# Three closing units at the half-wise norms, and an interleaved start of the product behind the joint attention

**Trace summary.** The page is one execution under the profiler, slowest core; times in us unless marked ns, Lnnn a source line. Parts: engine busy times, 40 slices in busy tenths (PEclk is TensorE's granted clock), DMA queues, the critical chain, the costliest instruction groups (busy, mean ns, idle before and its releaser), DMA issues.

```text
span 2581.4 us, 37858 instructions
## 1 busy us (share of the span) xinstructions
PE 2519.9 (98%) x13134; PEld 2081.7 (81%) x13134; DVE 1580.2 (61%) x2525; ACT 1047.8 (41%) x1663; POOL 271.3 (11%) x187
## 2 busy tenths in 40 slices
PE   8999999999999999999999999999999999999997
PEld 6887788888887788888888866788888888888886
DVE  6763765656578866555575886655556765744445
ACT  5333622223357852222254277553223523622333
POOL 2320100000220010000031100400001302200003
PEclk9999999999999999999999999999999999999999
DMA  3221444444420034444442100244444343333222
GB/s 136 74 83 54 133 146 147 138 149 142 148 82 26 26 104 137 150 139 147 146 134 79 49 1 2 82 136 141 142 150 141 99 146 120 103 98 102 93 95 82
DMA packets 79340, 277.50 MB, mean 107 GB/s; under 512 B 8448, under 2 KB 11904, under 8 KB 78720
## 3 DMA queue, kind: packets, MB, share of 16 engines
q1 hardware_dynamic: 58560, 205.55, 24.3%
q10 hardware_dynamic: 20672, 70.51, 8.3%
HBM read 273.92 MB, written 2.10 MB: 107 GB/s over the span
## 4 chain that ended last, share of the span: by engine, by line
PE 87%; DVE 6%; ACT 4%; issue 1%; POOL 1%; DMA 1%; ACTq 0%; SPq 0%; DVEq 0%; POOLq 0%
PE banks L2459 67%; PE banks L2639 5%; PE banks L2503 2%; PE banks L3078 1%; PE banks L2952 1%; PE banks L2673 1%; PE banks L3020 1%; PE banks L2928 1%; PE banks L3049 1%; ACT attn_e L1291 1%; ACT norm_sq L1152 1%; PE banks L2913 1%; DVE w_lo L1415 1%; DVE attn_e L2324 1%; DVE nsa_e L1982 0%
## 5 line engine op out<-in xcount | busy, mean ns | idle before, releaser
L685 ACT ACTIVATE w_hi<-w_raw 128x1024 fp32r<-128x1024 f32 x362 | 381.3, 1053 | 641.0 <-PE banks L2459 532.1
L2459 PE MATMUL banks<-h_hi,w_hi 128*128 128x512 f32 x1536 | 602.3, 392 | 0.7 <-DVE w_lo L1415 0.7
L2459 PE MATMUL banks<-h_hi,w_lo 128*128 128x512 f32 x1536 | 597.9, 389 | 0.0
L2459 PE MATMUL banks<-h_lo,w_hi 128*128 128x512 f32 x1536 | 597.7, 389 | 0.0
L1415 DVE TENSOR_TENSOR w_lo<-w_raw,w_hi 128x1024 fp32r<-128x1024 f32 x362 | 453.5, 1253 | 97.7 <-ACT w_hi L685 81.8
L2459 PE MATMUL banks<-g_hi,w_hi 128*128 128x512 f32 (+1 forms) x1100 | 421.8, 383 | 1.6 <-DVE g_lo L2360 0.9
L2459 PE MATMUL banks<-g_hi,w_lo 128*128 128x512 f32 (+1 forms) x1100 | 419.5, 381 | 0.0
L2459 PE MATMUL banks<-g_lo,w_hi 128*128 128x512 f32 (+1 forms) x1100 | 419.5, 381 | 0.0
L2459 PEld LDWEIGHTS banks<-h_hi,w_hi 128*128 128x128 f32 x1536 | 288.4, 188 | 63.1 <-issue 1.7
L2459 PEld LDWEIGHTS banks<-h_lo,w_hi 128*128 128x128 f32 x1536 | 288.4, 188 | 60.7 <-issue 1.7
L2459 PEld LDWEIGHTS banks<-h_hi,w_lo 128*128 128x128 f32 x1536 | 288.3, 188 | 60.1
(11 more groups left out here) (445 smaller groups left out, 3461.6 us busy)
## 6 DMA issues: line engine op xcount, KB each, us to landing
w_raw<-weights SPq DMA_DIRECT2D x384, 512.0 KB, 3.3
ada_raw<-ada ACTq DMA_DIRECT2D x112, 512.0 KB, 3.3
nsa_bias<-nsa_bias ACTq DMA_DIRECT2D x6, 512.0 KB, 3.6
x<-x SPq DMA_DIRECT2D x4, 512.0 KB, 6.8
out<-x SPq DMA_DIRECT2D x8, 256.0 KB, 2.1
mix_cum<-ret_tab ACTq DMA_DIRECT2D x1, 1024.0 KB, 4.8
rows_c<-c_rows ACTq DMA_DIRECT2D x1, 1024.0 KB, 5.3
nsa_w<-cmp_w ACTq DMA_DIRECT2D x1, 1024.0 KB, 5.6
```

What stands on the lines that cost most here:

```text
L685: act.activation(w_hi[s][:], w_raw[s][:], ACT.Copy).then_inc(w_hi_done, 1)
L2459: mm = pe.matmul(bank, w[slot][:, k, :], m[:, k, :], start=(n == 0 and a == 0), stop=(n == kts - 1 and a == 2))
```

**Timings so far.**

| what | value |
|---|---|
| time, median of 3 runs | 2585.76 us (2582.86 to 2589.31) |
| the profiled execution's own time | 2583.25 us |
| its span | 2581.4 us |
| PE busy | 2519.9 us (98%) |
| DVE busy | 1580.2 us (61%) |
| ACT busy | 1047.8 us (41%) |
| POOL busy | 271.3 us (11%) |
| PE's share of the chain that ended last | 87% |

**Reference program.**

```python
def layer_norm(x, g, b):
    xf = x.astype(jnp.float32)
    mu = jnp.mean(xf, axis=-1, keepdims=True)
    var = jnp.mean(jnp.square(xf - mu), axis=-1, keepdims=True)
    return ((xf - mu) * lax.rsqrt(var + EPS) * g + b).astype(x.dtype)

# first block ends:  return rmsnorm(h, final_norm)
# second block, for layer l:
    h = modulate(x, sh1, sc1)
    y = mixer(h)            # l = 0: joint attention over context and tokens, concat([diff, gqa]) @ attn_w_out
                            # l = 1: conv_mixer, (gate_b * y) @ conv_w_out
    x = layer_norm(DEEPNORM_ALPHA * x + g1 * y, ln_g[l, 0], ln_b[l, 0])
    h = modulate(x, sh2, sc2)
    x = layer_norm(DEEPNORM_ALPHA * x + g2 * sq_relu_mlp(h, mlp_w1[l], mlp_w2[l]), ln_g[l, 1], ln_b[l, 1])
```

**Modification.** Three units instead of two are closed by halves at every norm, in other banks; the weights of the opening units get a slot of their own and are split at other places in the queues; GpSimd's sums and VectorE's steps are put in another order. At the end of the joint attention the heads' sums and logarithms move, the weights of out2's second unit are split earlier, and out2's first two units are interleaved by input tile. The diff, cut to its core (the waits' counts that follow from three units are left out):

```diff
@@ slots of split weights, banks of the closing units
+        W6, _ = place("opening_", ROW_SCALE_AT - 7 * 4 * D, [("w_hi", [P, KT, P], F32R), ("w_lo", [P, KT, P], F32R)])
+        w_hi.append(W6["w_hi"])
+        w_lo.append(W6["w_lo"])
+        OPENING = (5, 3)
...
+        CLOSING_SLOTS, CLOSING_BANKS = (1, 0, 2), ((1, 0, 7), (5, 6, 7))
@@ GpSimd
+            def half_norm(r):
+
+                centred_sums(r)
+                half_sums(r, 0, 0)
+                half_sums(r, 0, 1)
+                half_sums(r, 1, 0)
+                if r < 8:
+                    low_chunk(r, 0, 0)
+                half_sums(r, 1, 1)
+                if r < 8:
+                    for c in range(1, 2 * 4):
+                        low_chunk(r, c // 4, c % 4)
@@ ScalarE, close_halves
-                m = 2 * (PAIRS[name] - 2)
                 split_hi(i, 0)
-                body(i - 1, 0, m)
+                body(i - 1, 0, 2 * (PAIRS[name] - 2))
                 split_hi_to(2, i, 1, 2 * i - 1)
+                square(0, 0)
                 if more:
-                    split_hi_to(1, i + 1, 0, 2 * i)
-                body(i - 1, 1, m + 1)
-                if more and r > 4:
-                    split_hi_to(3, i + 1, 1, 2 * i)
-                square(0, 0)
+                    split_hi_to(OPENING[0], i + 1, 0, 2 * i - 1)
                 square(0, 1)
-                if r == 4:
-                    split_hi_to(3, i + 1, 1, 2 * i)
+                square(0, 2)
+                if more:
+                    split_hi_to(OPENING[1], i + 1, 1, 2 * i - 1)
                 root_half(0)
+                square(1, 0)
+                if more:
+                    act.wait_ge(aux_done, max(1, r - 4))
+                chunk(0, 0)
                 if more:
                     split_hi_to(0, i + 2, 0, 2 * i + 1)
                 if r == 4:
                     load_ctx()
-                square(1, 0)
+                square(1, 1)
+                chunk(0, 1)
+                square(1, 2)
+                chunk(0, 2)
...
@@ ScalarE, joint attention
+                if j == 24:
+                    split_hi(PAIR0["out2"], 1)
+                if j >= ATT_JOBS:
+                    head_logarithm(2 * (j - ATT_JOBS))
...
@@ VectorE, gated_residual
+                p0 = PAIR0[name]
+                if begun:
+                    add(p0, 0, 0)
+                    split_lo(p0 + 1, 0)
+                    shifted(p0, 0, 0)
+                    add(p0, 1, 1, psum[2])
+                    shifted(p0, 1, 1)
                 if r:
-                    pairs(name, body, 0, PAIRS[name] - 2)
+                    pairs(name, body, 1 if begun else 0, PAIRS[name] - (3 if begun else 2))
                     close_halves(name, part, r, body)
@@ VectorE, close_halves
-                m = 2 * (PAIRS[name] - 2)
                 split_lo(i - 1, 1)
-                body(i - 1, 0, m)
+                body(i - 1, 0, 2 * (PAIRS[name] - 2))
                 split_lo(i, 0)
                 split_lo_to(2, i, 1)
-                body(i - 1, 1, m + 1)
+                take(0, 0)
                 if more:
-                    split_lo_to(1, i + 1, 0)
-                take(0, 0)
-                if more and r > 4:
-                    split_lo_to(3, i + 1, 1)
+                    split_lo_to(OPENING[0], i + 1, 0)
                 take(0, 1)
+                take(0, 2)
                 close(0)
                 centre(0, 0)
                 variance(0)
                 scale(0)
                 take(1, 0)
                 normal(0, 0)
-                if r == 4:
-                    split_lo_to(3, i + 1, 1)
+                if more:
+                    split_lo_to(OPENING[1], i + 1, 1)
                 centre(0, 1)
+                normal(0, 1)
                 take(1, 1)
-                normal(0, 1)
-                close(1)
                 centre(0, 2)
                 normal(0, 2)
-                variance(1)
+                take(1, 2)
+                close(1)
                 centre(0, 3)
                 normal(0, 3)
+                variance(1)
                 scale(1)
@@ VectorE, joint attention
+                        if i == 23:
+                            split_lo(PAIR0["out2"], 1)
...
             scaled_head(0)
+            low_out2(7)
             scaled_head(1)
-            low_out2(7)
@@ TensorE, close_halves
-                for s in range(2):
-                    pe.wait_ge(w_lo_done, 2 * i + s + 1)
-                    pe.wait_ge(bank_free[s], i)
-                    half_steps(psum[s], 2 * s, 0, hi, lo, range(kts), kts).then_inc(unit_half, 1)
-                half_steps(psum[6], 0, 1, hi, lo, range(6 if kts == KT else 5), kts)
+                def steps(half, u, part):
+                    return half_steps(psum[CLOSING_BANKS[half][u]], CLOSING_SLOTS[u], half, hi, lo, part, kts)
+
+                for u in range(3):
+                    pe.wait_ge(w_lo_done, 2 * i + u)
+                    if u < 2:
+                        pe.wait_ge(bank_free[(u + 1) % 2], i - 1 + u)
+                    steps(0, u, range(kts)).then_inc(unit_half, 1)
+                steps(1, 0, range(kts - 1))
                 sum_half(r, 0)
-                half_steps(psum[6], 0, 1, hi, lo, range(6 if kts == KT else 5, kts), kts).then_inc(unit_done, 1)
-                half_steps(psum[7], 2, 1, hi, lo, range(kts // 2), kts)
+                steps(1, 0, range(kts - 1, kts)).then_inc(unit_done, 1)
+                steps(1, 1, range(kts // 2))
                 spread_half(r, 0)
-                half_steps(psum[7], 2, 1, hi, lo, range(kts // 2, kts), kts).then_inc(unit_done, 1)
+                steps(1, 1, range(kts // 2, kts)).then_inc(unit_done, 1)
+                pe.wait_ge(bank_free[1], i + 1)
+                steps(1, 2, range(kts)).then_inc(unit_done, 1)
@@ TensorE, open_halves
                 first_steps(0)
+                pe.wait_ge(w_hi_done, 2 * (p0 + 1) + 1)
+                third_high(0, 0)
                 sum_half(r, 1)
                 steps(0, 0, 1)
                 steps(0, 1, 1)
-                pe.wait_ge(w_hi_done, 2 * (p0 + 1) + 1)
-                third_high(0, 0)
                 third_high(0, 1)
                 spread_half(r, 1)
@@ TensorE, joint attention
-                    if j == ATT_JOBS + 1:
-                        head_sums(2)
+                    if j >= ATT_JOBS:
+                        head_sums(2 * (j - ATT_JOBS))
                     turn_lot(j - 2, first)
...
                     if j == ATT_JOBS:
-                        head_sums(0)
                         head_sums(1)
-                    if j == ATT_JOBS + 1:
-                        head_sums(3)
                     if first > 15:
                         turn_lot(j - 2, first + 1)
+            head_sums(3)
             add_two_lots(N_TURNS - 2)
-            pairs("out2", g_hi, g_lo, fresh=(g_ready, G_BEFORE["attn_in"], (4, 5, 6, 7, 0, 1, 2, 3)), r=5)
+
+            def out2_steps(s, tiles):
...
+            out2_steps(0, (4, 5, 6))
+            pe.wait_ge(f_ln, 1)
+            out2_steps(1, (4, 5, 6))
+            out2_steps(0, (7, 0, 1))
+            out2_steps(1, (7, 0))
+            out2_steps(0, (2, 3))
+            out2_steps(1, (1, 2))
+            token_shift(p0)
+            out2_steps(1, (3,))
+            pairs("out2", g_hi, g_lo, first=1, r=5)
```

More of the change, by code:

```diff
@@ L518, in sums, with sums_of @@
                         ins.then_inc(acc_done, 1)
-            def centred_sums(r, tiles=range(KT)):
-                both = [(N["sq"], N["s2"], sq_done, 4 * KT + 6 * (r - 4), sq_half, 2 * (r - 4))]
+            def sums_of(r):
+                both = [(N["sq"], N["s2"], sq_done, 4 * KT + 5 * (r - 4), sq_half, 2 * (r - 4))]
                 if r > 4:
[L524 to L545, removed]
+                    both = [(N["xc"], N["s1"], xc_done, 5 * (r - 5), xc_half, 2 * (r - 5))] + both
@@ new lines, in sums_of, with centred_sums, half_sums @@
+                return both
+            def centred_sums(r):
+                for k in range(1, KT - 3):
+                    for src, acc, done, base, _, _ in sums_of(r):
+                        pool.wait_ge(done, base + k + 1)
+                        landed(pool.tensor_tensor(acc[:], src[:, 0, :] if k == 1 else acc[:], src[:, k, :], ALU.add))
+            def half_sums(r, half, u):
+                cols, k = half_cols(half), KT - 3 + u
+                for src, acc, _, _, done, base in sums_of(r):
+                    pool.wait_ge(done, 3 * (base + half) + u + 1)
+                    ins = pool.tensor_tensor(acc[:, cols], acc[:, cols], src[:, k, cols], ALU.add)
+                    if u == 0:
+                        landed(ins)
+                    else:
+                        ins.then_inc(acc_done, 1)
@@ new lines, in low_chunk @@
+            def low_chunk(r, half, c):
+                part = (slice(None), slice(2 * c, 2 * c + 2), half_cols(half))
+                pool.wait_ge(y_hi, 4 * KT + halves_before(r, half, 4) + c + 1)
```

(122 more changed lines are left out.)

**Effect.** The edit hardly moved the run time (+0.16%).

The changed kernel took 2590.4 us (median of 20 runs, 2587.81 to 2593.3) against 2585.5 us for the kernel before (20 runs), a ratio of 1.0016 with a 95% interval of 1.001 to 1.0023: it is slower by 4.9 us by the medians, where 7.1 us faster was forecast, and outside the range that was given. The profiled execution took 2589.62 us with a span of 2587.8 us, 6.4 us more than the span before.

What follows compares the result with a forecast made beforehand. The prediction took TensorE, busy for 98% of the span, to bound the kernel, so only its idle time could be won. It summed -6.2 + 1.4 + 2.0 - 0.8 - 3.5 = -7.1 us, to 2578.5 us, range 2572 to 2585.

Steps and rivals of the forecast that it cites:

- The wait for h_hi goes: At four half-wise norms, TensorE's whole wait for half 0's first rounded tiles goes: -6.2 us.
- Half 1's sums and scales are late by 0.5 us more at each of four norms: At four norms, half 1 has less time, so its sums and scales come some 0.5 us later: +2.0 us.
- Half-wide steps cost 1.4 us at five norms: At five norms, 48 half-wide steps of 0.119 us replace 24 full ones of 0.227 us: +1.4 us.
- The kernel's end: In the kernel's end, half 1's scales no longer queue behind a centring and a scaling on VectorE: -0.8 us.
- The attention's end: At the joint attention's end, interleaving out2's second unit fills 2.9 us and other waits may shrink a little: -3.5 us.
- The way to slower: Weight splits and one more small unit delay half 1's sums 3 us at four norms: about 2589 us; slower by >0.3%: 0.06.

Runs made afterwards that it cites:

- The norms' part alone: Changed kernel with the joint attention's end and out2's first two units put back as before, leaving the three closing units: 2594.46 us, ratio 1.0046.
- the attention's part alone: Kernel before plus only the rearranged joint attention's end and out2's interleaved first two units, norms closing two units: 2580.86 us, ratio 0.9983.

**Why the prediction was wrong.**

Each of these norms is taken by two halves of the tokens. Half 0's rounded tiles h_hi open the next product, and TensorE later needs half 1's sums over tokens (rows norm_s) and half 1's scales (rows norm_diag), which VectorE and ScalarE make.

The main cause: removing TensorE's wait for h_hi laid open the chain of half 1 behind it, and TensorE now waits longer for sums and scales than it had waited for h_hi. With 16 unread half-wide matmuls (1.9 us) in place of the wait for half 1's sums at norms 5 to 7, and with half 1's square root put back ahead of half 0's last tiles on ScalarE, the kernel took 2581.97 us instead of 2590.4 us, and norms 5 to 7 took as long, within 0.5 us each, as with two closing units.

- **The wait for h_hi goes, -6.2 us.** Right: the row is gone from the trace. A wait of 1.6 us for h_lo at these norms, which was not counted, went with it.
- **Half 1's sums and scales are late by 0.5 us more at each of four norms, +2.0 us.** This term failed: it was much too small. At norms 4 to 7 the waits for sums and scales went from 2.3 us (norm_diag 4.5 less the 2.7 in the end, and 0.5 for norm_s) to 15.2 us (9.4 + 3.0 + 6.4, less 1.6 and 2.0 in the end): +12.9 us. Some 10 us of it is half 1's: 1.8 to 1.9 us for the sums at each of the four norms and 0.7 to 1.6 us for the scales. Its last unit now ends after h_hi is there, and at norm 6 VectorE, busy with half 0's tiles, took it 1.1 us after it had ended. Some 3 us lie at half 0's sums (1.1, 0.3, 1.4 and 0.7 us at norms 4 to 7), which were priced at nothing; at norm 6 VectorE's take of half 0's second unit stands behind the split of the opening weights.
- **The order on ScalarE was not priced.** The change takes half 1's square root behind half 0's last pair of tiles where the kernel before took it ahead of them. The prediction did not speak of it. With the wait for the sums filled, putting the root back took 4.7 us off by the medians (2586.68 to 2581.97 us; 3.3 us when each is taken against the kernel before run beside it) and removed a wait of 1.6 us at each of three norms.
- **The granted clock was taken as constant.** It had been 1.00 at norms 4 to 7 before. After, it fell to 0.50 for 6 to 7 us behind the 1.8 us waits at norms 5 and 6. Filling that wait at norms 5 to 7 with matmuls that nobody reads kept the clock at 1.00 there and took 3.7 us off (2590.4 to 2586.68 us). The Trainium skill says on its page "TensorE: Matmul & The Clock Gate", in "Part 1: The HAM clock gate", that the array's clock has two levels and is set by how busy TensorE has been of late; the two levels and the matmuls' starts, 0.12 against 0.21 us apart, agree with it.
- **Half-wide steps cost 1.4 us at five norms.** Not measured by itself; no run isolates it. The spacing that it rests on, 0.12 us, holds in the trace after at the full clock.
- **The kernel's end, -0.8 us.** Right in kind: the wait for its scales fell from 2.7 to 2.0 us and that for its sums from 2.0 to 1.6 us, and the last stretch, with a unit run in it, shrank by 1.3 us.
- **The attention's end, -3.5 us.** Right, a little small: from the attention to out2's third unit the trace shows -4.8 us, of which 2.9 us is the interleaving of out2's first two units, as forecast. This part alone took 2580.86 us, 4.3 us less than before (ratio 0.9983, 0.9974 to 0.9993).
- **The way to slower** named half 1's sums, pushed back by 3 us at each of four norms by the weight splits and one more small unit, with about 2589 us. The place was right, but slower was given a chance of only 0.06. That the time came near is in part luck, for its sum has neither ScalarE's order nor the clock. How much the splits hold is open: at norm 6 the split takes 1.36 us of VectorE's time ahead of half 1's last two units, and no run moves it.

The norms' part alone took 2594.46 us (ratio 1.0046, 1.0032 to 1.006), so the change is a gain of some 4 us and a loss of 9 to 11 us put together. With the wait filled and the root put back the whole took 2581.97 us, no less than the attention's part alone at 2580.86 us: the closing by three units has moved the wait, not removed it. Moving half 1's sums ahead on VectorE is no way out: it halved the wait for the sums, delayed the tiles and the root behind them, and took 2602.16 us.

**What to carry to other kernels.**

A wait that stands ahead of another chain hides that chain: before counting the wait as a gain, lay out when the next thing that the engine needs will be ready, from the rows of the engines that make it, and count only the difference. In an in-order queue the short step that another engine waits for (a root of 0.28 us here) belongs ahead of the long ones that it does not wait for yet; behind them it stood for a wait of 1.6 us at each of norms 5 to 7, about as much as the wait for h_hi that the change removed there (1.4 to 1.5 us). Where TensorE pauses several times within a few microseconds, look at its granted clock in each stretch, and not only at the waits.

**What the runs showed of the hardware.**

In the changed kernel's profiled execution TensorE's clock fell to 0.50 behind idle stretches no longer than 1.8 us, at norms 5 and 6, and not at norm 7 with the same 1.8 us wait. It stayed low for 6 to 7 us there; at norms 4 to 7 in the executions of the other runs it stayed low for 3 to 10 us. The kernel before waited up to 1.5 us at norms 5 to 7 and 1.9 us at norm 4 and kept 1.00. With the norms' part alone the clock fell at norm 7 too, behind a wait of the same 1.8 us: the length of one wait did not tell whether it would fall.

VectorE's addition for the sums took 1.45 us at norm 6 and 0.42 us at the kernel's end, on the same 128x256 elements. At norm 6 GpSimd made h_lo at the same time, as its timeline after shows, and in the end it has none to make; the chain after has the end's addition:

```profile
2029.57 1.26 POOL L554 TENSOR_TENSOR h_lo<-norm_sq,h_hi 128x512 fp32r<-128x512 f32 x1 [0.65 <-ACT h_hi L1176]
```

```profile
2574.84 0.42 DVE norm_s L2127
```

The Trainium skill says on its page "SBUF — State Buffer", in "SBUF: two separate sides", that such an operation of VectorE with two inputs in SBUF and one of GpSimd that reads SBUF exclude each other for a whole instruction; the extra 1.0 us within GpSimd's 1.26 us agrees. So does VectorE's product for the scales at norm 6: it took 1.22 us beside GpSimd's step in the changed kernel, and 0.42 us with half 1's root put back, when no step of GpSimd ran beside it. No run moves GpSimd's step by itself.
